# A hybrid decoder layer on eight cores: mixer state stepped once per 128 tokens, three transposes moved from TensorE to DMA, loads and order of work set anew

**Trace summary.** The page is one execution under the profiler, slowest core; times in us unless marked ns, Lnnn a source line. Parts: engine busy times, 40 slices in busy tenths (PEclk is TensorE's granted clock), DMA queues, the critical chain, the costliest instruction groups (busy, mean ns, idle before and its releaser), DMA issues.

```text
span 1407.8 us, 21423 instructions; the slowest of 8 cores (1398.2 to 1407.8 us)
## 1 busy us (share of the span) xinstructions
PE 1334.1 (95%) x6832; PEld 634.7 (45%) x6832; DVE 648.1 (46%) x911; ACT 366.1 (26%) x773; POOL 242.4 (17%) x437
## 2 busy tenths in 40 slices
PE   4999999999999999999998887999999999999996
PEld 3444445554444444454543443444434444444442
DVE  1322144521112653678686788655634453112354
ACT  2111211122221015636463444333211001111000
POOL 1432200100100010232332243212200000000000
PEclk9999999999999999999999999999999999999998
DMA  7799987787957749052349656876994325444021
GB/s 150 105 159 166 144 140 157 153 128 126 147 108 151 162 107 195 24 91 75 76 79 249 175 141 167 164 150 135 185 189 74 85 90 135 76 77 73 15 107 60
DMA packets 100027, 175.60 MB, mean 125 GB/s; under 512 B 55888, under 2 KB 59984, under 8 KB 97616
## 3 DMA queue, kind: packets, MB, share of 16 engines
q0 software_dynamic: 23184, 77.08, 35.9%
q1 hardware_dynamic: 76448, 96.10, 26.2%
q10 hardware_dynamic: 288, 1.05, 0.2%
HBM read 199.30 MB, written 39.39 MB: 170 GB/s over the span
## 4 chain that ended last, share of the span: by engine, by line
PE 88%; DMA 4%; issue 3%; ACT 3%; DVE 2%; POOL 0%; DVEq 0%; POOLq 0%; SPq 0%; ACTq 0%
PE ps L402 84%; PE ps L410 2%; DMA arena<-wf_in 1%; DMA arena<-cols 1%; DMA arena<-k2s 1%; PE ps L1227 1%; PE ps L1171 1%; DVE arena L482 0%; ACT arena L1044 0%; DVE arena L530 0%; DVE arena L499 0%; ACT L1022 0%; ACT L1018 0%; DVE arena L526 0%; ACT arena L1018 0%
## 5 line engine op out<-in xcount | busy, mean ns | idle before, releaser
L402 PE MATMUL ps<-arena 128*128 128x512 bf16 (+2 forms) x6048 | 1287.4, 373 | 28.5 <-ACT arena L1018 6.4
L402 PEld LDWEIGHTS ps<-arena 128*128 128x128 bf16 x6048 | 582.5, 99 | 695.1 <-issue 51.8
L679 DVE SCALAR_TENSOR_TENSOR arena<-arena,ps 128x512 bf16<-128x512 f32 x176 | 120.9, 687 | 388.0 <-PE ps L402 379.3
L655 ACT ACTIVATE arena<-ps 128x512 f32<-128x512 f32 x132 | 78.7, 596 | 276.2 <-PE ps L402 276.2
L482 DVE SCALAR_TENSOR_TENSOR arena<-arena,ps 128x512 f32<-128x512 f32 x128 | 87.6, 685 | 135.5 <-PE ps L402 132.2
L711 POOL DMA_DIRECT2D arena<-wf_in x88 | 47.8, 544 | 486.8 <-PE ps L402 482.7
L526 DVE SCALAR_TENSOR_TENSOR arena<-arena 128x1024 f32<-128x1024 f32 x64 | 84.1, 1313 | 54.9 <-POOL arena L514 54.8
L499 DVE BATCH_NORM_STATS2 arena<-arena 128x6 f32<-128x512 f32 x128 | 88.3, 690 | 12.7 <-DVE arena L482 12.4
L512 POOL TENSOR_SCALAR arena<-arena 128x1 f32<-128x1 f32 x64 | 17.1, 267 | 383.1 <-DVE arena L505 382.9
L530 DVE SCALAR_TENSOR_TENSOR arena<-arena 128x1024 f32<-128x1024 f32 x64 | 81.8, 1278 | 1.0 <-DVE arena L526 0.7
L410 PE MATMUL ps<-arena 128*128 128x128 bf16 x400 | 34.0, 230 | 28.1 <-DVE arena L575 18.5
(11 more groups left out here) (98 smaller groups left out, 522.3 us busy)
## 6 DMA issues: line engine op xcount, KB each, us to landing
arena<-wf_in POOLq DMA_DIRECT2D x88, 512.0 KB, 6.8
resid<-arena SPq DMA_DIRECT2D x48, 512.0 KB, 3.7
arena<-resid SPq DMA_DIRECT2D x48, 512.0 KB, 5.4
arena<-wf_out POOLq DMA_DIRECT2D x44, 256.0 KB, 10.8
out<-arena SPq DMA_DIRECT2D x16, 512.0 KB, 2.6
arena<-x SPq DMA_DIRECT2D x14, 512.0 KB, 5.4
arena<-lngb SPq DMA_DIRECT2D x10, 512.0 KB, 13.4
arena<-wmi POOLq DMA_DIRECT2D x4, 1024.0 KB, 20.2
```

The lines of the kernel that those rows point to most:

```text
L402: ins = e.matmul(out, l, r, start=(i == 0), stop=(i == n - 1))
L655: e.activation(sg[n % 2], ps(key), AF.Silu).then_inc(free(key), 1)
L679: e.scalar_tensor_tensor(H[:, j, tg * TG:(tg + 1) * TG], sg[n % 2], factor, ps(uk), ALU.mult, ALU.mult).then_inc(free(uk), 1)
```

**Starting point.**

| | us |
|---|---|
| median of the 2 runs shown | 1412.92 |
| the two runs | 1409.21, 1416.63 |
| the profiled execution | 1409.34 |
| its span, slowest of 8 cores (the others from 1398.2) | 1407.8 |
| mean granted clock of that core | 0.985 |

**Computes.**

```
h = LN(a*h + 0.5*swiglu(h, w1_in, w1_out))          # FFN1
proj = h @ w_mix_in ; q, f, i, g, v = split(proj)    # each 512 wide, 4 heads of 128
q = silu(q) ; forget = lb + (1-lb)*sigmoid(f) ; k = 1 - forget
S_t = diag(forget_t) S_{t-1} + k_t i_t^T ; o_t = S_t^T q_t
o = o * rsqrt(mean(o^2) + eps) * gnorm * silu(g)
p = (windowed causal means of v - v) @ pool_w * pool_scale
h = LN(a*h + concat(o, p) @ w_mix_out)               # mixer
h = LN(a*h + softmax(h wq (mem wk)^T / 16) (mem wv) wo)   # memory attention
h = LN(a*h + 0.5*swiglu(h, w2_in, w2_out))          # FFN2
```

**Modification.**

- The scan still restarts every 64 tokens, but the cumulated decays of the first 64 tokens of a tile are shifted by their last value (`Lc`), so that the origin is mid-tile. Scores, state product and read of the state then work on 128 tokens at once, and the state takes one step a tile (15 steps in place of 32) with a decay `G` made from two neighbouring `Lc`. The scores leave out the quarter in which keys come after queries; the mask is a predicated copy onto a zeroed tile.
- `kd`, `on` and the attention's exponentials are transposed by DMA, issued by SP. `gnorm` is multiplied into `wmo` once on VectorE.
- K2 and V2 are issued by GpSimd, K2 after the last `f` and `q` chain, V2 after the last `i` and `g` chain. So are the layer norm's gains, `bands` and `wvp`.
- The first instruction of VectorE's constants moves behind the start. All keys are new; the score banks of attention tiles 8 to 15 are 4 and 5 in place of 6 and 7; the output weights of FFN2 are spaced by 7.6 planned us to the last.

```diff
...
+PACE = dict(lead=16.844, win=59.939, tile0=59.842, ltile=23.86, a1=9.972, atile1=10.84, atile2=10.905, f2=17.557, step2=4.522)
...
+MIX = dict(sc=-2.319, mask=-1.008, pm=3.053, add=3.764, mul=0.258, sb=16.072, o=4.913, osq=5.991, ostd=6.368, osg=3.236,
+           on=11.051, on_tr=9.527, pool=-0.628, pool_xt=3.406, out=20.918)
+ATT = dict(exp=4.19, rec=5.925, norm=9.889, et=8.827, out=19.607)
...
+PB = dict(sc=2, pm=3, o=4, pool=5, as1=0, as2=4)
+LN = dict(mom=0.285, var=1.375, std=1.7, cen=3.372, nrm=6.551, nb=8.918, store=8.363, tr=12.825)
...
+PROJ_AT = dict(f=(-0.294, 10.21, 8.556, 8.8), i=(13.258, 20.427, 23.291, 20.439), q=(33.161, 32.484, 34.033, 34.408),
+               g=(26.265, 43.04, 48.709, 53.6), v=(45.417, 49.686, 38.949, 52.981))
+PROJ = sorted([(kind, j, off) for kind, offs in PROJ_AT.items() for j, off in enumerate(offs)], key=lambda t: t[2])
+MIXW = dict(tanh=2.283, log=15.306, log_h=-3.609, cum=16.472, cum_h=0.151, exp=22.41, exp_h=1.446, nexp=22.057, kd=19.87,
+            kd_h=2.366, gl=17.492, g=27.955, kt=26.186, kt_h=4.508, qd=-0.714)
...
-                elif j < 18:
-                    yield F2 + 6.8 * j
                 else:
-                    yield max(t_res(47, 1), F2 + 120.0) + 0.1 * j
+                    yield F2 + 7.6 * j if j < 18 else max(t_res(47, 1), F2 + 130.0) + 7.6 * (j - 18)
...
         def const_dve(e):
-            yield -50.0
+            yield F1 + 19.0
...
+            e.memset(Lc, 0.0).then_inc(sem("m_l0"), 1)
             e.memset(Sf, 0.0)
-            e.memset(Sb[0], 0.0).then_inc(sem("state0"), 1)
+            e.memset(Sb[0], 0.0)
+            e.memset(sT[0], 0.0)
+            e.memset(sT[1], 0.0).then_inc(sem("state0"), 1)
+            e.dma_start(out=bands, in_=band_d).then_inc(sem("bands"), 16)
...
+        def att_load_pool(e):
+            for to, src, name, kinds in ((K2, k2_d, "k2", "fq"), (V2, v2_d, "v2", "ig")):
+                yield t_w(3) + max(max(PROJ_AT[kind]) for kind in kinds) + 2.0
+                for kind in kinds:
+                    for k in range(4):
+                        e.wait_ge(full((kind, 3, k)), after((kind, 3, k)))
+                e.dma_start(out=to.rearrange("p k n -> p (k n)"), in_=src).then_inc(sem(name), 16)
...
-                    e.tensor_tensor_scan(C[:, h, :], scanmask, C[:, h, :], 0.0, ALU.mult, ALU.add).then_inc(sem("m_cum"), 1)
+                    e.tensor_tensor_scan(C[:, h, :], scanmask, C[:, h, :], 0.0, ALU.mult, ALU.add).then_inc(sem("m_scan"), 1)
+                    last = Lc[:, h, 1 + 8 * u:9 + 8 * u]
+                    e.wait_ge(sem("m_scan"), n + 1)
+                    e.tensor_copy(last, C[:, h, :].rearrange("p (c b) -> p c b", b=64)[:, :, 63]).then_inc(sem("m_l"), 1)
+                    first = C[:, h, :].rearrange("p (t c b) -> p t c b", t=4, c=2)[:, :, 0, :]
+                    e.wait_ge(sem("m_l"), n + 1)
+                    e.tensor_tensor(first, first, last.rearrange("p (t c) -> p t c", c=2)[:, :, 0:1].to_broadcast([128, 4, 64]),
+                                    ALU.subtract).then_inc(sem("m_cum"), 1)
...
+                pairs = Lc[:, :, 8 * u:8 * u + 8].rearrange("p h (t c) -> p h t c", c=2)
+                e.tensor_tensor(Gl, pairs[:, :, :, 0], pairs[:, :, :, 1], ALU.add).then_inc(sem("m_gl"), 1)
...
+                e.activation(G[:, :, 4 * u:4 * u + 4], Gl, AF.Exp).then_inc(sem("m_g"), 1)
...
+                    e.dma_start_transpose(out=ktok[u % 2][:, 8 * hp:8 * hp + 8, :],
+                                          in_=kd[u % 2][:, 2 * hp:2 * hp + 2, :].rearrange("p a b -> p (a b)")).then_inc(
+                        sem(f"m_kt{hp}"), 16)
...
-                    ins = e.matmul(ps(key)[:, h * 128:(h + 1) * 128], kd[u % 2][:, h, t0:t0 + 128], qd[u % 2][:, h, t0:t0 + 128],
-                                   start=True, stop=True)
+                    e.matmul(ps(key)[0:64, h * 128:(h + 1) * 128], kd[u % 2][:, h, t0:t0 + 64], qd[u % 2][:, h, t0:t0 + 128],
+                             start=True, stop=True)
+                    ins = e.matmul(ps(key)[64:128, h * 128 + 64:(h + 1) * 128], kd[u % 2][:, h, t0 + 64:t0 + 128],
+                                   qd[u % 2][:, h, t0 + 64:t0 + 128], start=True, stop=True)
...
+                e.copy_predicated(sT[i % 2], mask.bitcast(I32).unsqueeze(1).to_broadcast([128, 4, 128]),
+                                  ps(key).rearrange("p (a b) -> p a b", a=4)).then_inc(free(key), 1)
...
-                    ins = e.matmul(ps(key)[:, h * 128:(h + 1) * 128], ktok[u % 2][r0:r0 + 64, t, h, :],
-                                   itok[i % 6][r0:r0 + 64, h * 128:(h + 1) * 128], start=True, stop=True)
+                    ins = e.matmul(ps(key)[:, h * 128:(h + 1) * 128], ktok[u % 2][:, 4 * h + t, :],
+                                   itok[i % 6][:, h * 128:(h + 1) * 128], start=True, stop=True)
...
+                e.tensor_tensor(Sf, Sf, G[:, :, i + 1:i + 2].to_broadcast([128, 4, 128]), ALU.mult).then_inc(sem("m_smul"), 1)
...
-                for c in range(2):
-                    yield t_tile(i) + MIX[f"in{c}"]
-                    kc = 2 * i + c
-                    if kc:
-                        e.wait_ge(sem("m_sb"), kc)
-                    else:
-                        e.wait_ge(sem("state0"), 1)
-                    for h in range(4):
-                        ins = e.matmul(o[64 * c:64 * c + 64, h * 128:(h + 1) * 128], qd[u % 2][:, h, t0 + 64 * c:t0 + 64 * c + 64],
-                                       Sb[kc % 2][:, h, :], start=False, stop=(h == 3), skip_group_check=True)
-                    ins.then_inc(full(key) if c else sem("m_int0"), 1)
+                for h in range(4):
+                    ins = e.matmul(o[:, h * 128:(h + 1) * 128], qd[u % 2][:, h, t0:t0 + 128], Sb[i % 2][:, h, :],
+                                   start=False, stop=(h == 3), skip_group_check=True)
+                ins.then_inc(full(key), 1)
...
+        def mix_on_sp(e):
             for i in range(NT):
                 yield t_tile(i) + MIX["on_tr"]
-                key = ("on", i)
                 e.wait_ge(free(("o", i)), after(("o", i)))
-                bank_free(e, key)
-                transposes(e, key, [on[i % 2][:, h * 128:(h + 1) * 128] for h in range(4)]).then_inc(full(key), 1)
+                mt_free(e, i)
+                e.dma_start_transpose(out=MT[i % 2][:, 0:4, :], in_=on[i % 2]).then_inc(sem(f"m_ont{i % 2}"), 16)
+
+        def mix_gnorm_dve(e):
+
+            for nh in range(2):
+                yield t_tile(0) + 6.0 + nh
+                e.wait_ge(sem("cols"), 16)
+                e.wait_ge(sem(f"mix_o{nh}"), 16)
+                rows = wmo[:, nh, 0:4, :].rearrange("p k n -> p (k n)")
+                e.tensor_scalar(rows, rows, cols[:, C_GN:C_GN + 1], None, ALU.mult).then_inc(sem("wmo_gn"), 1)
...
+        def att_et_sp(e):
             for i in range(NT):
                 yield t_a(i) + ATT["et"]
-                key = ("et", i)
                 e.wait_ge(sem("a_nrm"), i + 1)
-                bank_free(e, key)
-                transposes(e, key, [exps(i)[:, c // 2, (c % 2) * 128:(c % 2 + 1) * 128] for c in range(KC)]).then_inc(full(key), 1)
-
-        def att_et_act(e):
-            for i in range(NT):
-                yield t_a(i) + ATT["et_xt"]
-                key = ("et", i)
-                e.wait_ge(full(key), after(key))
-                if i >= 2:
+                if i < 2:
+                    e.wait_ge(full(("sc", 11)), after(("sc", 11)))
+                    for hp in range(2):
+                        e.wait_ge(sem(f"m_kt{hp}"), 16 * 3)
+                else:
                     e.wait_ge(full(("y", 32 + i - 2, 1)), after(("y", 32 + i - 2, 1)))
-                e.activation(exps_t(i), bank_bf16(key, KC), AF.Identity).then_inc(free(key), 1)
+                e.dma_start_transpose(out=exps_t(i), in_=exps(i).rearrange("p a b -> p (a b)")).then_inc(sem(f"a_et{i % 2}"), 16)
...
```

More of the change, by code:

```diff
@@ L84, in t_tile @@
 def t_tile(i):
-    return M0 + WIN + TILE * i if i < 12 else W4 + LTILE * (i - 12)
+    return TILE0 + TILE * i if i < 12 else W4 + LTILE * (i - 12)
 def t_a(i):
@@ L164, in bank_table @@
             plan.append((t_w(u) + off, n % 2, (kind, u, j)))
-        for hp in range(2):
-            plan.append((t_w(u) + T_KT[hp], PB["kT"], ("kT", u, hp)))
     for i in range(NT):
@@ L1010, in mix_proj_act @@
                 for kind, j, off in PROJ:
-                    yield t_w(u) + off + 1.8
+                    yield t_w(u) + off + MIXW["tanh"]
                     key = (kind, u, j)
@@ L1115, in mix_kt_pe @@
-                    transposes(e, key, [kd[u % 2][:, 2 * hp + hl, t * 128:(t + 1) * 128] for hl in range(2) for t in range(4)]).then_inc(
-                        full(key), 1)
-        def mix_kt_act(e):
-            for u in range(4):
-                for hp in range(2):
-                    yield t_w(u) + T_KT[hp] + 0.8
-                    key = ("kT", u, hp)
-                    e.wait_ge(full(key), after(key))
```

(31 more changed lines are left out.)

175 lines of the change are left out of this document (71 added, 104 removed), and 3 rows, old and new, of the table PROJ.

**After the run.** Faster: a run takes 1.9% less time than it did.

The changed kernel takes 1389.75 us (median of 11 runs, 1373.49 to 1571.93) against 1412.05 for the kernel before on the same chip; the ratio is 0.981 (95% interval 0.977 to 0.985). It is faster, by 1.9%; whether it passes 2% is open, as 0.980 lies inside the interval, and I had given "faster by over 2%" 0.75. By the medians some 22 of the 47 us that I forecast arrived, and the time lies in the range of 1345 to 1393.

What follows compares the result with a forecast made beforehand. TensorE, busy 1334.1 of 1407.8 us, was taken as the bound. Gains 5.5-1+10.7+7.4+20+4.8 = 47.4 made the span 1360.4; with 1.5 around it and 3.6 for the median, about 1366 us, range 1345 to 1393.

Steps and rivals of the forecast that it cites:

- the prediction's own signs: Trace marks to confirm it, among them PE waits for DMA transposes below 3 us; waits for them in output chains refute it.
- The start: Before the first gate chain: moving VectorE's subtraction behind the first casts starts PE earlier, gaining 5.5 us (3 to 7).
- The first window: First mixer window: later scans cost 2 us, key transposes leaving PE save 0.9; together +1 us (-1 to +6).
- Small matmuls: Mixer tiles 0 to 11: full-size matmul groups and fewer transposes on PE save 10.7 us (6 to 13).
- The window's stall: Mixer windows 1 to 3: PE's 3.8 us stall behind ScalarE's alternating tanh and Ln goes, saving 7.4 us net (3 to 11.4).
- The rival that each window keeps its stall: Mixer windows: the new order fails and stalls stay, 1373 us; counted within the forecast's range, no chance of its own.
- K2, V2 and the mixed stretch: Last four mixer tiles beside first attention tiles: earlier K2, V2 loads and less PE work save 20 us (8 to 27).
- DMA transposes: Mixer output and attention exponentials: transposes by DMA hide in slack and cost nothing unless landing passes about 8 us.
- FFN2's first half: Exponentials' transposes off PE save 3.6 us, a weight wait 3.2, new waits cost 2; together -4.8 us (0 to 7).
- the late transposes: Rival, mixed stretch and after: transposes pass the slack by 2 us for each of 16 attention tiles, 1398 us; chance 0.15.
- VectorE as the bound: Rival: VectorE holds the mixed stretch, which gains 8 us instead of 20, giving 1378 us; chance 0.22.
- The slower rival: DMA becomes the bound from 880 to 1048 us; stretched 1.5 times, the stage grows by 84 us to 1450; chance 0.08.

Runs made afterwards that it cites:

- late: The changed kernel, but GpSimd issues FFN2's first four weight blocks and the two LayerNorm rows some tens of us later; 1372.85 us, ratio 0.974.
- on_pe: The changed kernel, but the mixer's output is again transposed by TensorE instead of by DMA; 1401.04 us, ratio 0.994.
- b_start: The kernel before with one edit of the change: VectorE's subtraction that needs the late small transfer moves behind the first casts; 1405.38 us, ratio 0.994.
- kv_sp: The changed kernel, but K2 and V2 are loaded from SP's queue instead of GpSimd's; 1372.64 us, ratio 0.971.
- pieces: The changed kernel, but K2, V2 and each of FFN2's first four weight blocks are loaded by four instructions, a quarter of the columns each; 1375.78 us, ratio 0.971.
- late_g: The changed kernel with only the two LayerNorm rows issued later, FFN2's four weight blocks left in place; 1385.81 us, ratio 0.983.
- late_pieces: As late, but each of FFN2's first four weight blocks goes out in four quarters of its columns; 1371.91 us, ratio 0.970.
- guard: As late, but each of FFN2's first four weight blocks waits until the transposed output of tile 12, 13, 14 or 15 has landed; 1381.62 us, ratio 0.979.
- spread: As late, but FFN2's first four weight blocks are issued one by one, about 10 us apart, between tiles 13 and 15; 1376.30 us, ratio 0.973.
- on_pe2: The changed kernel with the mixer's output transposed by TensorE as in on_pe, but in bank 4 and later in the tile; 1386.93 us, ratio 0.981.

**Why the prediction was right and wrong.**

By its own steps, with the slowest core of each profile (core 3 before, core 2 after): tile 0 came at 551.7 instead of 562.2 (-10.5; forecast -5.5+1 = -4.5); tiles 0 to 11 took 149.2 instead of 175.4 (-26.2; forecast -10.7-7.4 = -18.1); tile 11 to the last matmul took 676.4 instead of 657.5 (+18.9; forecast -20-4.8 = -24.8). The sum is -17.8, the difference of the spans. A forecast of -47.4 was 6 and 8 us short on two steps and 44 wrong on the third. That the time lies in the range is owed in part to these errors having opposite signs. By the prediction's own signs its third step was wrong: PE waits for transposes were to stay below 3 us in all and are 38.9, and PE waits for them in the output chains.

To see where the third step went wrong, I cut it at two events that every kernel has: VectorE's first maximum of attention scores, and ScalarE's first activation of an FFN2 gate. Medians of eight cores, in us:

| stretch | before | the change | late | on_pe |
|---|---|---|---|---|
| tile 11 to the first attention maximum | 30.5 | 48.0 | 31.4 | 33.4 |
| from there to FFN2's first gate | 115.2 | 100.4 | 113.7 | 100.2 |
| share of it that VectorE is busy | 0.83 | 0.86 | 0.77 | 0.87 |
| from there to PE's last matmul | 508.9 | 505.9 | 501.7 | 501.7 |
| all three | 654.2 | 657.8 | 647.5 | 636.0 |

- **The start**: right, a little small. 5.5 forecast (3 to 7), 6.9 at the first gate and 7.7 at tile 0 in `b_start`.
- **The first window**: wrong sign. +1 (-1 to +6) forecast; what is left of tile 0's 10.6 us after the start's 7.7 is -2.9.
- **Small matmuls**: right mechanism, size too small. I take one window from scores to scores (588.64 to 653.51 before, 588.39 to 645.18 after) and give each group the time from its start to the next instruction's. The small groups fall from 12.8 to 6.0 us; 0.6 us of the 12.8 is the low clock behind the stall, so that this term is -6.2 a window, against -3.6 by my prices. The largest part of the gap is the scores, which I took to cost 0.45 us more a tile (0.67 for the eight). They cost 0.32 before and 0.34 after. Before and after:

```profile
588.64 0.39 PE L1140 MATMUL ps<-arena 128*128 128x128 bf16 x4
588.96 0.40 PE L1171 MATMUL ps<-arena 64*128 64x128 bf16 x4
```

```profile
588.39 0.24 PE L1141 MATMUL ps<-arena 128*64 128x128 bf16 x1
...
588.74 4.07 PE L400 MATMUL ps<-arena 128*128 128x512 bf16 x24
```

- **The window's stall**: right. Of 3.8 us each I counted 2.5 net. Before, a window has 2.2 us idle and 1.6 of low clock; after, 1.7 idle and a clock of 1.00, so it is 2.1. No ScalarE wait in the window is above 1.06. The rival that each window keeps its stall fell.
- **K2, V2 and the mixed stretch** (-20, 8 to 27): what it says of this stretch came. No wait for K2 is left, and beside the attention tiles 115.2 us became 100.4 with VectorE busy 86%; I had 99.4 at 86%. On the slowest core it is 104.4. Whether VectorE sets these 100 us is open: `on_pe`, `kv_sp`, `pieces` and `late_g` have 100 to 101 as well, `late` 113.7 with its wait of 17 us inside, and no run took work off VectorE there.
- **DMA transposes** (priced at nothing): the step that failed. From tile 11 to the first attention tile the time rose by 17.5 us in the median and from 32.2 to 54.1 on the slowest core, and the two waits of 11.83 and 10.92 us stand there; in `late` and `on_pe`, where these transposes land in time or are gone, it is 31.4 and 33.4. "They hide unless landing passes about 8 us" was right as a condition. But the 5.7 us were taken in a quiet stretch, and the stretch that matters was not quiet. I had the evidence in the earlier trace rows: SP's transpose held for 17.3 us. I put it down to K2 in its own queue and took it away with K2. K2, V2 and the weight blocks' traffic stayed; only the queue changed. Then nobody on PE waited for that transpose, which was LayerNorm's. The change put in transposes for which PE does wait, and left that traffic in place. The figures of the Trainium skill that the prediction set against this step (VectorE: DVE Perf Modes, § The three transpose paths) are 390 ns on TensorE and 1309 ns by DMA for 128x128. The trace agrees that the DMA is the slower one (2.4 us against 0.22 for 128x512), but that difference was hidden; what cost time was the traffic beside it.
- **FFN2's first half** (-4.8): I had let the 3.1 us wait for a weight block go. On core 2 two such waits of 3.16 and 5.73 us stand at 993 to 1015, three cores have 7.5 us or more of them there, and DMA is busy 1.01. The term itself came: on the four cores that nothing holds up, the rest behind FFN2's first gate takes 500.8 to 501.7 us against 508.9 before. On the slowest it is 517.9 against 510.1. `late`, late_pieces and guard have such cores too; I made no run that removes these waits.
- **The scatter**: no step of mine had it. Three cores have spans of 1353.3 to 1359.2 against a median of 1404.5 before, about the 47 us forecast; the median core's last matmul comes 30.6 us earlier (1391.8 to 1361.2), the slowest core's 17.8. The measured time is that of the slowest of eight, so a collision that happens on some cores costs almost its full size.

Of the rivals, the late transposes (0.15, 1398 us) named the cause, with 2 us too many for each of sixteen attention tiles; in fact a few early ones are, and PE's longest wait for one is 8.1 to 19.0 us, depending on the core. VectorE as the bound (0.22) is untested beside the attention tiles, as said above. The slower rival, DMA as the bound after 880, fell: the stage did not stretch by half.

Five experiments beat the kernel before by over 2%: `late_pieces`, `kv_sp`, `pieces`, `spread` and `late` stand at ratios of 0.970 to 0.974, and the intervals of the first four lie below that of the change. 1372 us is close to the forecast of 1366, but partly by luck: in `late`, with the mixer's transposes in time up to tile 14, tile 11 to the end takes 6.7 us less than before, where I had forecast 24.8, and the two steps ahead of it make up for that. From tile 11 on the best kernel is `on_pe`, with 636.0 us against 654.2: its transposes on TensorE cost 37 us before tile 11 and nothing that shows behind it. A kernel that transposes tiles 0 to 11 by DMA and the last four by TensorE was not run. Its stages from `on_pe` and the change would add up to 551 + 151 + 636 = 1338 us to the last matmul, against 1391.8 before; that is an estimate, and `on_pe2` shows that slow packets can come back.

**What to carry to other kernels.**

A transfer that PE waits for is priced at its landing time in the traffic of the stretch in which it will run, not in a quiet one; a held transfer already in the profile is a price to be kept until it is shown what held it. Before a transpose goes to the DMA, list what other queues issue within 15 us of it and what its own queue holds ahead of it, and move those loads first. With eight cores, look at the spread of the spans after a change: here the median core gained 30.6 us and the slowest 17.8, and the slowest had the longest waits for transposes and weights.

**What the runs showed that I had not expected.**

With four whole weight blocks (2 MB) in another queue and a 512 KB load ahead in its own, a 128x512 transpose lands after 14.7 to 17.2 us on every core, against 2.4 us alone, with the two queues' packets going one for one. Cutting the blocks into packets of a quarter took this to 9.1 to 12.7. Near K2's load, such traffic can also come to a near standstill of 4 us. Single packets then take up to 9 to 12 us; packets of over 4 us are on seven of the eight cores of the change, and on none in `late`. In tight chains, eight matmuls with 64 columns of weights cost PE 0.34 us, no more than four full ones do there before (0.32). And where rows are contiguous on both sides, writing them as shorter rows left the packets at 16,384 bytes.
